# Making the normed feed-forward input by token group during the last tile of the output projection

## The edit

In each layer the casts to h_hi (ScalarE) and the rests h_lo (VectorE) of the feed-forward input are issued inside the last tile of the output projection. ScalarE waits for the last tile's product of group g, and then makes that group's eight pieces (the eighth also waits for the residual add); this stands ahead of the split of the second weight tile of the next stage, where before it stood behind it. VectorE makes the group's eight rests right after the residual add of that group. Its loop over pairs of tiles runs one turn less, and the last pair is written out behind it. The two feed-forward blocks lose the same instructions, and the wait for the whole last tile.

```diff
-        def act_stage(act, s, work=None):
+        def act_stage(act, s, work=None, turn=None):
...
                 if work:
                     work(count // 2 - 1, slot)
                 n = bases[s + 1] + slot
+                if slot and turn:
+                    turn()
                 if n < n_tiles:
                     act_hi(act, 0, slot, bases[s + 1], tiles_k[n])
+
+        def act_turn(act, norm, h, s):
+
+            def turn():
+                for g in range(NG):
+                    act.wait_ge(sm["product_done"], (bases[s + 1] - 1) * NG + g + 1)
+                    act_h(act, norm, h, [(i, g) for i in range(KT)])
+            return turn
...
-        def dve_residual(dve, s, after=None):
-
-            def pair(j):
+        def dve_residual(dve, s, after=None, turn=None):
+
+            def pair(j, turn=None):
                 for slot in range(2):
                     i = 2 * j + slot
                     for g, (c0, cn) in enumerate(GROUPS):
...
+                        if turn and slot:
+                            turn(g)
                     if after:
                         after(i)
-            repeat(dve, 0, KT // 2, pair)
+            if turn is None:
+                repeat(dve, 0, KT // 2, pair)
+            else:
+                repeat(dve, 0, KT // 2 - 1, pair)
+                pair(KT // 2 - 1, turn)
+
+        def dve_turn(dve, norm, h):
+
+            return lambda g: dve_h(dve, norm, h, [(i, g) for i in range(KT)], h * KT * NG + g * KT)
...
-            act_stage(act, 1)
+            act_stage(act, 1, turn=act_turn(act, 1, 2, 1))
...
-                act.wait_ge(sm["product_done"], bases[groups[0][0]] * NG)
-                act_h(act, norm, h, by_group)
...
-            act_stage(act, S_IN[1] + 1)
+            act_stage(act, S_IN[1] + 1, turn=act_turn(act, 3, 5, S_IN[1] + 1))
...
-            dve_residual(dve, 1)
+            dve_residual(dve, 1, turn=dve_turn(dve, 1, 2))
...
-                dve_h(dve, norm, h, by_group, h * KT * NG)
...
-            dve_residual(dve, S_IN[1] + 1)
+            dve_residual(dve, S_IN[1] + 1, turn=dve_turn(dve, 3, 5))
```

## The program it belongs to

```python
def rmsnorm(x, g):
    xf = x.astype(jnp.float32)
    y = xf * lax.rsqrt(jnp.mean(xf * xf, axis=-1, keepdims=True) + RMS_EPS)
    return (y * g.astype(jnp.float32)).astype(x.dtype)

def swiglu(h, wg, wu, wd):
    return (jax.nn.silu(h @ wg) * (h @ wu)) @ wd

for i in range(DEPTH):                       # DEPTH = 2
    h = rmsnorm(x, norm_mix_g[i])
    ...                                      # two mixers per layer
    x = x + jnp.concatenate([oa, ob], axis=-1) @ w_out_e[j]      # layer 1: [oc, od] @ w_out_o[j]
    h = rmsnorm(x, norm_ffn_g[i])
    xs[gi] = x + swiglu(h, ffn_w_gate[i], ffn_w_up[i], ffn_w_down[i])
```

## Baseline

| | before |
|---|---|
| median of three runs | 3079.1 us (3076.35 to 3082.09) |
| profiled execution, its own time | 3077.25 us |
| its span in the trace | 3075.1 us |
| mean granted TensorE clock | 0.969 of full speed |
| TensorE matmul busy (PE) | 2827.9 us, 92% |
| VectorE (DVE) / ScalarE (ACT) / GpSimd (POOL) busy | 1222.3 / 753.4 / 811.9 us |
| chain that ended last | PE 87%, DVE 8%, ACT 2%, issue 2%, DMA 1% |
| one residual add on VectorE (L681) | 0.535 us mean, 240 of them |
| one h_lo piece on VectorE (L455) | 0.539 / 0.607 / 2.702 us (min / median / max) |
| all waits of TensorE for h_lo (L455) | 18.8 us in 3 waits, the longest 8.7 us |

### Its profile

The page is one execution under the profiler, slowest core; times in us unless marked ns, Lnnn a source line. Parts: engine busy times, 40 slices in busy tenths (PEclk is TensorE's granted clock), DMA queues, the critical chain, the costliest instruction groups (busy, mean ns, idle before and its releaser), DMA issues.

```text
span 3075.1 us, 58817 instructions
## 1 busy us (share of the span) xinstructions
PE 2827.9 (92%) x24335; PEld 2689.7 (87%) x24335; DVE 1222.3 (40%) x2402; ACT 753.4 (24%) x1371; POOL 811.9 (26%) x575
## 2 busy tenths in 40 slices
PE   4997777877999999999999999798989999999996
PEld 4997566765799999999999999676989999999996
DVE  6117666675513222121123599974232211121123
ACT  2001344334513121121112310256131111121211
POOL 3212000000162223232236422110532322232345
PEclk9998899998999999999999999899999999999998
DMA  4694000000211111111111211200311111111112
GB/s 123 65 68 54 2 3 3 4 3 20 80 41 38 45 48 40 50 41 43 46 46 36 108 48 41 94 1 4 103 36 36 52 44 45 48 36 53 41 40 74
DMA packets 54003, 138.68 MB, mean 45 GB/s; under 512 B 7248, under 2 KB 23248, under 8 KB 53584
## 3 DMA queue, kind: packets, MB, share of 16 engines
q1 hardware_dynamic: 53840, 136.31, 17.9%
HBM read 119.71 MB, written 16.59 MB: 44 GB/s over the span
## 4 chain that ended last, share of the span: by engine, by line
PE 87%; DVE 8%; ACT 2%; issue 2%; DMA 1%; SPq 0%; ACTq 0%; DVEq 0%; POOLq 0%; POOL 0%
PE PS L319 24%; PE PS L321 24%; PE PS L320 24%; PE PS L1436 3%; PE PS L1387 2%; PE PS L882 1%; PE PS L1462 1%; PE PS L985 1%; DVE zc L1614 1%; PE PS L997 1%; PE PS L935 1%; DVE xx L1316 1%; DVE c_s L1537 1%; DVE h_lo L455 1%; PE PS L1000 1%
## 5 line engine op out<-in xcount | busy, mean ns | idle before, releaser
L319 PE MATMUL PS<-h_hi,w_hi 128*128 128x384 f32 (+1 forms) x3456 | 1135.0, 328 | 63.8 <-POOL w_lo L411 26.3
L320 PE MATMUL PS<-h_lo,w_hi 128*128 128x384 f32 (+1 forms) x3456 | 1132.8, 328 | 0.0
L321 PE MATMUL PS<-h_hi,w_lo 128*128 128x384 f32 (+1 forms) x3456 | 1132.6, 328 | 0.0
L411 POOL TENSOR_TENSOR w_lo<-w_raw,w_hi 128x1024 fp32r<-128x1024 f32 (+2 forms) x208 | 470.2, 2261 | 1113.3 <-ACT w_hi L389 1113.3
L319 PEld LDWEIGHTS PS<-h_hi,w_hi 128*128 128x128 f32 x3456 | 652.8, 189 | 65.0 <-issue 64.7
L320 PEld LDWEIGHTS PS<-h_lo,w_hi 128*128 128x128 f32 x3456 | 652.6, 189 | 0.3
L321 PEld LDWEIGHTS PS<-h_hi,w_lo 128*128 128x128 f32 x3456 | 652.5, 189 | 0.0
L389 ACT ACTIVATE w_hi<-w_raw 128x1024 fp32r<-128x1024 f32 (+2 forms) x208 | 201.8, 971 | 916.5 <-PE PS L321 880.1
L681 DVE TENSOR_TENSOR x<-PS,x 128x384 f32 (+1 forms) x240 | 128.3, 535 | 556.8 <-PE PS L321 551.4
L321 PE MATMUL PS<-hid_hi,w_lo 128*128 128x384 f32 (+1 forms) x1056 | 346.9, 328 | 0.0
L319 PE MATMUL PS<-hid_hi,w_hi 128*128 128x384 f32 (+1 forms) x1056 | 346.7, 328 | 0.0
(11 more groups left out here) (245 smaller groups left out, 2706.4 us busy)
## 6 DMA issues: line engine op xcount, KB each, us to landing
w_raw<-in_w_gu SPq DMA_DIRECT2D x88, 512.0 KB, 3.5
w_raw<-in_w_d SPq DMA_DIRECT2D x48, 384.0 KB, 3.1
w_raw<-in_w_e SPq DMA_DIRECT2D x20, 512.0 KB, 9.0
w_raw<-in_w_o SPq DMA_DIRECT2D x20, 512.0 KB, 3.5
x<-in_x SPq DMA_DIRECT2D x4, 1536.0 KB, 9.1
x_home<-x SPq DMA_DIRECT2D x1, 4352.0 KB, 13.9
w_raw<-in_w_oe SPq DMA_DIRECT2D x8, 512.0 KB, 3.5
w_raw<-in_w_d SPq DMA_DIRECT2D x16, 256.0 KB, 2.7
```

The costliest lines, as they stand in the source:

```text
L319: pe.matmul(out, w_h, a_h, start=k == 0, stop=False)
L320: pe.matmul(out, w_h, a_l, start=False, stop=False)
L321: last = pe.matmul(out, w_l, a_h, start=False, stop=k == kn - 1)
L411: pool.tensor_tensor(w_lo[slot][:, 0:kn, :], w_raw[slot][:, 0:kn, :], w_hi[slot][:, 0:kn, :].bitcast(F32), ALU.subtract).then_inc(sm["w_lo ...
```

## Expected

TensorE was taken as the limit; removing its idle time and clock falls at both layer turns (8.75 + 8.74 + 2.29 + 2.68 = 22.5 us) gave 3079.1 - 22.5 = 3056.6 us. Predicted 3057 us, range 3052 to 3066.

## Timing with the edit

About level: a run takes 0.29% less time than it did.

The change made the kernel faster by less than half of what was forecast: 3072.0 us median (3065.4 to 3076.9, 14 runs) against 3079.8 us (3074.8 to 3085.6, 14 runs), ratio 0.9971 with a 95% interval of 0.9963 to 0.9979. As a saving that is 8.9 us, between 6.5 and 11.4; the two medians lie 7.8 us apart. Forecast were 3057 us and a saving of 22.5 us, with a range of 3052 to 3066 us.

What follows compares the result with a forecast made beforehand.

Steps and rivals of the forecast that it cites:

- Where the time lay: At each layer's turn TensorE idles 8.75 and 8.74 us, then runs at a lowered clock; later stages only shift.
- The size of the prize: Both waits and the clock falls in the first feed-forward tiles go entirely: 8.75 + 8.74 + 2.29 + 2.68 = 22.5 us.
- The pace of the passes: Around the last projection tile's end: group 0 ready 2.4 us early, groups 1 and 2 following at some 4.2 us each.
- the forecast schedule: Group 0 ready 2.4 us before the last projection tile ends, groups 1 and 2 about 1.5 and 5.3 us after.
- The strongest counter-case: After first feed-forward tile: late split and stuck residual adds stop TensorE over 14 us per layer, near 3088 us; slower 0.03.
- The smaller danger: After the first feed-forward tile: a similar TensorE wait, called more likely, eats a few microseconds of the gain.

Runs made afterwards that it cites:

- changed, second trace: The changed kernel run again unaltered, on another chip, against the kernel before the change: 3071.9 us, ratio 0.9972 (0.9961 to 0.9982).

## Looking back

### Why the prediction was wrong

The measured outcome: the change took 8.9 us (6.5 to 11.4) from 3079.8 us, not 22.5 us. The main cause is that VectorE, which makes the rests h_lo of the feed-forward input (24 pieces, in one pass of eight for each of three token groups), was held up by GpSimd during every one of its passes, so that h_lo came late for token groups 1 and 2. That left TensorE with new waits of 0.73 + 2.91 us per layer and, in three of four places, a granted clock that fell to 0.67 or 0.68 behind the longer one. It is shown by removal: with GpSimd's squares of the last feature tile cut to 8 tokens a group there was no wait left, the first feed-forward tile took 11.79 us in both layers, and the kernel (whose sums of squares lack the rest of that tile) took 0.9935 (0.9921 to 0.9948) of the time before, that is 20.0 us less.

Stage by stage, from the end of the last projection tile to the start of TensorE's products of the sums of squares, which follow the first feed-forward tile, both layers added, beside the saving by the timed ratio ((1 - ratio) x 3079.5 us). The stages come from one trace each and are good to some 0.3 us in both layers together. "w_lo put off" means that GpSimd makes w_lo of the second feed-forward weight tile only behind all of h_lo:

| kernel | stage, layer 0 + layer 1 | saved in the stage | saved by the ratio (interval) |
|---|---|---|---|
| before | 22.89 + 22.62 us | | |
| changed | 17.46 + 15.81 us | 12.2 us | 8.9 us (6.5 to 11.4) |
| changed, second trace | 17.35 + 17.35 us | 10.8 us | 8.6 us (5.5 to 12.0) |
| changed, w_lo put off | 13.68 + 13.68 us | 18.2 us | 15.4 us (11.1 to 19.7) |
| changed, squares cut | 11.79 + 11.79 us | 21.9 us | 20.0 us (16.0 to 24.3) |
| changed, both | 11.79 + 11.79 us | 21.9 us | 21.2 us (17.2 to 25.6) |
| before, w_lo put off | 20.23 + 21.33 us | 4.0 us | 4.6 us (1.8 to 7.4) |

Point by point:

- *Where the time lay: right.* The prediction said that TensorE stands idle for 8.75 us at the turn of each layer, pays about 2 us more through the clock, and that all stages behind only shift. With the waits removed the whole of it came back: 21.9 us in the stage, 20.0 and 21.2 us in the time.
- *The size of the prize: 0.65 us too high.* The first tile of layer 1 was read as 14.53 us from a window that reached into the products of the sums of squares. They start at 2273.88 us, so the tile, from 2260.00 us, took 13.88 us, and the prize was 8.75 + 2.29 + 8.74 + 2.03 = 21.8 us.
- *The pace of the passes: wrong, and this is the step that failed.* The prediction let groups 1 and 2 follow at 4.2 us each, ScalarE's pace, and counted VectorE only with its last subtraction. It saw in the old trace that VectorE was "held up while GpSimd makes w_lo", and then put nothing for a hold-up into the sum: it had that w_lo run from about 6.4 to 9 us after the end of the tile, behind the last pass, and left out GpSimd's squares. Its two figures for groups 1 and 2, +1.5 and +5.3 us, do not follow from its own 4.2 us each either (that gives +1.8 and +6.0 us), but both pairs are early enough for TensorE. Measured, groups 0, 1 and 2 were ready 1.2 us before and 4.9 and 12.2 us after the end of the last tile, where -2.4, +1.5 and +5.3 us had been forecast and TensorE could use them at 0, +4.2 and +8.3 us. With w_lo put off and the squares cut they were ready at -2.5, +2.2 and +6.3 us: there the forecast schedule held within 1 us. Between the passes stand two residual adds of 0.5 us that the forecast left out.
- *What the collisions cost.* The three passes (384, 384 and 320 columns a rest) took 5.70, 5.65 and 6.99 us with GpSimd's work beside them and 4.33, 4.32 and 3.78 us without. The squares cost 1.4 and 1.3 us in the first two passes and 1.1 us in the third (4.87 - 3.78), w_lo 2.1 us (6.99 - 4.87). That is 5.9 us of delay against 2.1 us of slack, and 3.64 us of waits were left.
- *Why squares that take 0.8 to 1.2 us mattered most.* GpSimd waits for VectorE's residual add of each group, and VectorE turns to its next pass at the same moment. So the change itself set the two engines going together, three times in each layer. Being late, VectorE then also met w_lo: with the squares cut alone, w_lo started only when the last pass was nearly over, and TensorE did not wait. That the squares weigh more is read from the stage (21.9 us saved without them, 18.2 us with w_lo put off); the intervals of the two times overlap.
- *The strongest counter-case: did not happen.* The prediction feared that ScalarE's late split of the second weight tile, stuck behind 24 casts, or residual adds stuck behind VectorE's subtractions would stop TensorE after the first tile. Neither the late split of the second weight tile nor its w_lo stopped TensorE: there is no wait for either at this place, even with w_lo put off until 927.82 us and finished at 930.2 us, ahead of TensorE's use of it at 933.40 us. The smaller danger that the prediction named, such a wait that eats a few microseconds of the gain, came near in kind but at another place: inside the first tile, ahead of groups 1 and 2, and for h_lo. The saving fell 13.6 us short of the forecast 22.5 us, where the range had room for 9.4 us. The price of the counter-case itself, 3088 us, would need 15.7 us per layer on top of 3056.6 us; no run here shows it.
- *The clock.* Behind a wait of 8.7 us, and of 6.6 us with w_lo put off in the kernel before, the granted clock was down in both layers (0.83 and 0.87 over the first tile of layer 0); behind 2.91 us it fell to 0.67 or 0.68 in three of four places and stayed at 1.00 in one; behind 0.74 and 0.78 us, with w_lo put off in the changed kernel, it stayed at 1.00 in both layers. One fall costs 5.13 - 3.61 = 1.5 us in the third group. That is why the first trace of the changed kernel saved more in the stage (12.2 us) than the second one (10.8 us).

The hold-up is this case's measurement, and the Trainium skill states the rule for it. "SBUF — State Buffer", section "Who interferes with whom", says that a VectorE instruction with two SBUF inputs contends with a GpSimd instruction that reads SBUF, for a port pair that one of them holds for its whole instruction while the other stands still, and that the order of issue decides who is blocked. The traces agree in both directions: a rest (inputs x and h_hi, both in SBUF) took 2.67 us beside a w_lo of 2.63 us instead of 0.54 us, and with the squares cut alone, where VectorE was ahead, w_lo took 3.05 us instead of 2.39 us. The runs show who delays whom; that it is the port pair, and no other shared part, rests on that page.

What stays open: the ratios put the saving 3.3 and 2.2 us below the reading of the stage in the two traces of the changed kernel. The intervals reach 2.5 and 3.4 us upwards, so this is at the edge of the noise, and its cause is not shown.

### What to carry to other kernels

Moving work under a busy engine takes away only what the slowest helper leaves: sum that helper's whole pass (rests, adds between them, and every GpSimd job that runs beside it) and hold it against the pace at which the busy engine asks for groups, not only the time to the first group. When a VectorE result releases a GpSimd job, and VectorE goes straight on to work with two SBUF inputs, as the rests have here, the two start together: in this case each token group lost 1.1 to 1.4 us by it. Put the GpSimd job elsewhere: here one wait for GpSimd that puts off a single weight split was worth about another 6.5 us of 3079 us (ratio 0.9950 against 0.9971; the intervals just touch, and the trace shows 6 us in the stage).

### What the runs showed of the hardware that was not expected

- A VectorE rest of 128 x 384 is recorded at 0.60 us but runs back to back at 0.54 us (4.33 us for eight); sums by the recorded duration are a tenth too high.
- Two traces of the changed kernel, with the same waits in the stage to 0.01 us, differed by 10.2 us in span, the slower one taken on another chip than the other experiments; 7.3 us of that lay ahead of the changed stage, where the granted clock in the mixer stage was 0.90 instead of 0.95 to 0.97.
